# Low parts of weight panels at three borders: from VectorE to GpSimd

### Which function is being tuned?

```python
def _rms_norm(x, g):
    xf = x.astype(jnp.float32)
    y = xf * lax.rsqrt(jnp.mean(xf * xf, axis=-1, keepdims=True) + NORM_EPS)
    return (y * g).astype(x.dtype)
...
        h = h + _rms_norm(m, norm_g[layer, 1])
        f = _squared_relu_mlp(_rms_norm(h, norm_g[layer, 2]), ffn_w1[layer], ffn_w2[layer])
        h = h + _rms_norm(f, norm_g[layer, 3])
```

### What does the change do?

At the three borders GpSimd subtracts for panels 0 to 3 of the next stage: panel 0 after it has summed the squares of the first half, panels 1 to 3 after those of the second half. VectorE drops these four and keeps panels 4 to 6. Both engines wait for the low parts of earlier panels, so that the semaphore still counts in order.

```diff
+        def pool_split(pool, m):
+
+            pool.wait_ge(hi_done, m + 1)
+            pool.wait_ge(lo_done, m)
+            nc.gpsimd.tensor_tensor(ring[:, m % RING, 1], raw[:, m % RING], ring[:, m % RING, 0].bitcast(F32),
+                                    ALU.subtract).then_inc(lo_done, 1)
...
+        def pool_splits(pool, name, s):
+
+            for i in ((0,), (1, 2, 3))[s]:
+                pool_split(pool, BASE[name] + i)
...
                     elif what == "out":
                         out(1, i)
-                    else:
+                    elif i >= 4:
+                        dve.wait_ge(lo_done, BASE[name] + i)
                         dve_split(dve, BASE[name] + i - AHEAD)
...
                         nc.gpsimd.tensor_tensor(part[:, half(s)], xf[:, 0, 0:HT] if 2 * q + c == 1 else part[:, half(s)],
                                                 xf[:, q, half(c)], ALU.add).then_inc(sem("post_part"), 1)
+                pool_splits(pool, "ffn0", s)
             pool_squares(pool, 1)
             pool_post_full(pool, 1)
             for s in range(2):
                 for q in range(3):
                     pool_post_half(pool, 1, s, q)
+                pool_splits(pool, "sgu_in", s)
...
                 nc.gpsimd.tensor_tensor(part[:, half(s)], part[:, half(s)], xf[:, 2, half(s)], ALU.add)\
                     .then_inc(sem("post_part"), 1)
+                pool_splits(pool, "ffn1", s)
```

### What does the profiler show before the change?

One profiled execution on the slowest core, in us unless ns is written; L12 is line 12 of the kernel. 1 busy time (PEld: TensorE's weight loads), 2 busy tenths in 40 slices (PEclk: granted clock), 3 DMA queues, 4 the chain that ended last, 5 costly groups with the idle time before them and its releaser, 6 DMA issues.

```text
span 2107.7 us, 29756 instructions
## 1 busy us (share of the span) xinstructions
PE 2069.0 (98%) x11586; PEld 1740.3 (83%) x11586; DVE 1080.9 (51%) x1733; ACT 823.5 (39%) x1395; POOL 194.1 (9%) x168
## 2 busy tenths in 40 slices
PE   9999899999999999999999999999999999999997
PEld 7887788888888788889888888978888898888887
DVE  7557757343345637527443434837544645344344
ACT  7325545232233533324332322636545336223232
POOL 1001000200002001210210003502000211000000
PEclk9999999999999999999999999999999999999999
DMA  5222003333332322232333322332112322332321
GB/s 194 82 79 71 12 24 107 91 100 99 100 90 81 111 90 82 90 98 71 110 91 99 100 90 80 106 100 75 42 61 71 100 71 90 97 101 93 100 80 40
DMA packets 52051, 182.73 MB, mean 87 GB/s; under 512 B 5872, under 2 KB 8064, under 8 KB 51936
## 3 DMA queue, kind: packets, MB, share of 16 engines
q1 hardware_dynamic: 50112, 173.26, 26.5%
q0 software_dynamic: 1824, 7.85, 1.1%
HBM read 178.99 MB, written 2.10 MB: 86 GB/s over the span
## 4 chain that ended last, share of the span: by engine, by line
PE 89%; DVE 7%; ACT 2%; issue 1%; DMA 0%; SPq 0%; POOL 0%; ACTq 0%; DVEq 0%
PE ps L357 59%; PE ps L1029 5%; PE ps L437 4%; PE ps L1692 3%; PE ps L1614 3%; PE ps L469 2%; PE ps L974 2%; PE ps L1012 2%; PE ps L991 2%; DVE ring L330 1%; PE ps L782 1%; PE ps L1468 1%; DVE acc L555 1%; DVE h L560 1%; DVE xa L569 1%
## 5 line engine op out<-in xcount | busy, mean ns | idle before, releaser
L357 PE MATMUL ps<-xa,ring 128*128 128x512 f32 x3240 | 749.0, 391 | 2.0 <-DVE xa L634 1.0
L357 PEld LDWEIGHTS ps<-xa,ring 128*128 128x128 f32 x3240 | 605.6, 188 | 131.5 <-issue 3.4
L323 ACT ACTIVATE ring<-raw 128x1024 fp32r<-128x1024 f32 x320 | 336.5, 1054 | 489.9 <-PE ps L357 392.3
L330 DVE TENSOR_TENSOR ring<-raw,ring 128x1024 fp32r<-128x1024 f32 x320 | 409.8, 1283 | 208.1 <-ACT ring L323 207.3
L357 PE MATMUL ps<-xb,ring 128*128 128x512 f32 x2208 | 502.6, 389 | 0.0
L357 PEld LDWEIGHTS ps<-xb,ring 128*128 128x128 f32 x2208 | 414.4, 188 | 86.1
L907 DVE TENSOR_TENSOR ffsq<-relu 128x512 f32<-128x512 f32 x96 | 66.4, 691 | 179.2 <-ACT relu L866 179.0
L924 DVE TENSOR_TENSOR acc<-acc,ps 128x512 f32<-128x512 f32 x68 | 46.8, 688 | 196.3 <-PE ps L357 196.3
L866 ACT ACTIVATE relu<-ps 128x512 f32<-128x512 f32 x64 | 38.1, 596 | 183.8 <-PE ps L357 183.7
L1029 PE MATMUL ps<-xa,ring 128*128 128x512 f32 x432 | 108.0, 400 | 0.0
L910 DVE TENSOR_TENSOR xb<-ffsq,xb 128x512 fp32r<-128x512 f32 x96 | 66.5, 693 | 75.9 <-ACT xb L858 75.9
(11 more groups left out here) (358 smaller groups left out, 2077.7 us busy)
## 6 DMA issues: line engine op xcount, KB each, us to landing
raw<-in_stream SPq DMA_DIRECT2D x320, 512.0 KB, 3.5
t<-in_rpb POOLq DMA_DIRECT2D x8, 448.0 KB, 6.5
h<-in_x SPq DMA_DIRECT2D x8, 256.0 KB, 6.4
c_w<-in_cmp_w POOLq DMA_DIRECT2D x4, 512.0 KB, 4.1
out_y<-h SPq DMA_DIRECT2D x16, 128.0 KB, 1.9
cons<-in_con SPq DMA_DIRECT2D x1, 610.0 KB, 8.2
raw<-in_stream SPq DMA_DIRECT2D x2, 256.0 KB, 3.6
wst<-in_w_s POOLq DMA_DIRECT2D x1, 512.0 KB, 5.0
```

The source lines that it names most:

```text
L323: nc.scalar.activation(ring[:, m % RING, 0], raw[:, m % RING], ACT.Copy).then_inc(hi_done, 1)
L330: nc.vector.tensor_tensor(ring[:, m % RING, 1], raw[:, m % RING], ring[:, m % RING, 0].bitcast(F32), ALU.subtract).then_inc(lo_done, 1)
L357: mm = nc.tensor.matmul(bank[:, :], ring[:, n % RING, w, k * P:(k + 1) * P], operand[:, k, xx], start=(start and i == 0 and w == 0 and xx ...
```

### What were the times without the change?

| | |
|---|---|
| time, median of 3 runs | 2111.16 us (2109.61 to 2112.78) |
| time of the profiled execution | 2109.47 us |
| its span | 2107.7 us |
| TensorE (PE) busy | 2069.0 us, 98% |
| VectorE (DVE) busy | 1080.9 us, 51% |
| ScalarE (ACT) busy | 823.5 us, 39% |
| GpSimd (POOL) busy | 194.1 us, 9% |
| granted TensorE clock, mean | 0.996 of full speed |

### What was predicted before the run?

TensorE was taken as the limit (98% busy), now and then waiting at the three borders. About +1 us net from the borders plus 1 us for GpSimd slowed beside VectorE gave 2113 us, range 2110 to 2119.

### Did it help?

The edit hardly moved the run time (+0.35%).

| | before | after |
|---|---|---|
| time, median (14 runs each) | 2110.63 us | 2115.41 us |
| ratio | | 1.0035, 95% interval 1.0027 to 1.0043 |
| time of the profiled execution | 2109.47 us | 2117.97 us |
| its span | 2107.7 us | 2116.2 us |
| TensorE busy | 2069.0 us | 2074.0 us |

The change makes the kernel 0.35% slower; the ratio is worth 7.4 us (0.0035 x 2110.63), the two medians differ by 4.8 us and the spans of the two traces by 8.5 us. The executions after fall into two groups: nine took 2113.9 to 2116.6 us at a mean granted clock of 0.995 or 0.996, five took 2118.0 to 2121.8 us at 0.992 or 0.993, and the profiled one is of the second. VectorE gave away twelve subtractions and was nevertheless busy for 5.3 us more. That is the first line to stop at.

A forecast was written before the change was run, and what follows sets the result against it.

The forecast's parts named there:

- VectorE is relieved of some 4.8 us at each border: At each border VectorE drops four subtractions of about 1.2 us; TensorE's 0.93 us and 0.5 us second-half waits vanish at the first.
- the net loss at 0.3, 0.1 and 0.5 us per border: Later panels minus removed second-half waits: +0.3 us at the first border, +0.1 and +0.5 us at the others.
- 1 us added for GpSimd being slowed beside a busy VectorE: Allowance of 1 us over the kernel for GpSimd running slower while VectorE is busy.
- One subtraction takes 2.84 us on GpSimd: Each 128x1024 subtraction at the borders was put at about 2.84 us, from a 128x896 row of 2486 ns.
- the rival that hung on 3.6 us: At 3.6 us per subtraction, splits lag TensorE: about 2 us more per border, about 2119 us; all slower outcomes 0.31.
- Panel 1's low part comes about 2 us later than VectorE delivered it: First border: low part at 322.3 instead of 320.1 us, TensorE ending the first half about 1.7 us later.
- The likeliest size, 2 us slower: Whole kernel: about +1 us from the borders and 1 us for slowed GpSimd, giving 2113 us; same 0.64.
- the net loss of about 1 us that was summed: Three borders together: VectorE's gain nearly all spent on later panels, leaving about +1 us.
- A range up to 2119 us: Whole kernel: range 2110 to 2119 us, with about 2119 us the result of the 3.6 us case.

### Why was the prediction right in its range and wrong in its size?

The main cause of the slowdown is that GpSimd's subtraction of a panel stops VectorE, and above all that the last of them does so directly ahead of VectorE's second reciprocal, the instruction that opens the second half of the tokens at a border. While GpSimd read two operands from SBUF for 2.4 us, the VectorE instructions with two operands in SBUF that lay beside it were held until it was done: adds of 0.42 us took 2.06 us and low parts of 0.48 us took 2.59 us. The pair of low parts ahead of the reciprocal took 2.73 us instead of 0.89 us, 1.84 us more, and this at each of the three borders: 5.5 us in the two traces. With memsets of about the same length in GpSimd's place, so that the panels were just as late but GpSimd read nothing, the kernel took 2109.70 us, ratio to before 1.0002 (0.9993 to 1.0011), against 1.0035 for the change. Subtractions of the same size added to the unchanged kernel, with results nobody used, made it 17.1 us slower. The Trainium skill, page "SBUF — State Buffer", section "Who interferes with whom", states this: a VectorE instruction with two SBUF inputs contends with a GpSimd instruction that reads SBUF, but not with one that only writes it; the lock is exclusive, and the order of issue decides who blocks. These traces agree: VectorE's add was held beside a subtraction that had started before it and kept its 0.42 us beside the memset.

Point by point:

- *VectorE is relieved of some 4.8 us at each border, so it is early in the second half and TensorE's waits there vanish.* This is the step that failed. The relief was there (four times 1.14 us), but VectorE's second reciprocal came 2.70 us later at the first border, 3.11 and 2.83 us at the others, and TensorE's wait before the last blocks stayed at 1.0 to 1.2 us. Two things stood in the way. The second reciprocal needs the row sum of squares, and TensorE finishes that only behind the late panel 1, so even with memsets, without any hold by the subtractions, it came 0.89 us later at the first border; the relief was spent on waiting for ScalarE, though with memsets TensorE's waits before the last blocks did vanish. And the last hold added 1.84 us at every border. I put the net loss at 0.3, 0.1 and 0.5 us per border; the delays of the reciprocals, 8.64 us together, are as large as the 8.5 us by which the two traces differ.
- *1 us added for GpSimd being slowed beside a busy VectorE.* The contention was thought of, with its main victim the wrong way round: GpSimd's subtractions took 2.37 to 2.53 us, hardly more beside a busy VectorE than beside an idle one (2.40 us), while VectorE paid. The trace of before held the hint: two 128x256 adds of GpSimd took 2.48 us beside one of VectorE's panel subtractions and 1.6 us elsewhere, so one of the two engines does wait for the other.
- *One subtraction takes 2.84 us on GpSimd.* It took 2.40 us in the median. The rate of a 128x896 instruction was too slow a measure, and the rival that hung on 3.6 us did not occur.
- *Panel 1's low part comes about 2 us later than VectorE delivered it, and TensorE is later by 1.7 us at the end of the first half.* Right for the panel: counted from the first reciprocal, TensorE started on it 1.96 us later at the first border, after a wait of 4.03 us (about 2 us at each of the others). Too small for TensorE: it ended the first half 26.19 us after the first reciprocal, before 23.20 us, 3.0 us later. Not foreseen was that the mean granted clock after the wait was 0.59 for 4.2 us, so that twelve matmuls took 2.93 us instead of 1.70 us and the row sum behind them was late as well.
- *The likeliest size, 2 us slower.* The measured ratio is worth 7.4 us. With memsets, that is with the lateness and without the hold, the kernel lost 0.0002 of its time, close to the net loss of about 1 us that was summed. The term that was missing is the hold.
- *A range up to 2119 us.* That 2115.41 us lies in it is in part luck: its upper part stood for GpSimd falling behind TensorE's pace at 3.6 us per subtraction, and what filled it was another cost.

Lateness and hold work together, however. The holds alone do not make the change a loss: with panel 1 given back to VectorE the two remaining holds (3.77 us at the first border) were nearly paid for by three saved subtractions (3.42 us), and the kernel was at 1.0002 of before. In the full change the lateness of panel 1 had already spent VectorE's relief on waiting for ScalarE. The first two holds only filled this waiting (5.34 us with memsets, 1.56 us in the change); the last hold, that of panel 3's subtraction, had no waiting left to fill. One part is not the hold's: at the second border 1.6 us come from a clock that fell after a wait of 2.07 us in the change and did not after 2.08 us with memsets, and why is open.

### What carries over to other kernels?

Before work moves from a busy engine to an idle one, ask which SBUF operands both would read at the same time. Here a GpSimd subtraction held VectorE where it lay beside an instruction with two SBUF operands, and not where VectorE was idle or had an operand in PSUM; a GpSimd memset did not hold it at all. A hold costs the kernel time only where VectorE would not have waited anyway. Moving one subtraction of each border to where VectorE stands still made the kernel 4.2 us faster (2.3 to 6.1 us); moving three more gave all of it back and 7 us besides. In a chain of engines, look for what sets the start of the next phase, here one reciprocal, and add up what the change does to that instruction's start.

### What did the runs show of the hardware?

- GpSimd's 128x1024 subtraction took 2.40 us, 1.97 times VectorE's 1.22 us. The Trainium skill, page "GPSIMD Engine Reference", section "3.1 Elementwise — side-by-side cycle accounting", gives a ratio of 1.96 for an fp32 tensor-tensor add of 2048 elements; the traces agree at 1024.
- Between two such subtractions issued back to back VectorE got exactly one held instruction through: the pair took 5.04 us instead of 4.80 us, and the add and the low part each ended 0.28 us after one of GpSimd's instructions.
- A memset of 128x1024 on GpSimd, 0.95 us, left VectorE's instructions at their usual length (an add 0.42 us).
- In the change TensorE's granted clock fell to a mean of 0.58 to 0.59 over about 4 us after waits of 4.03, 2.07 and 1.95 us; before, around the wait of 0.95 us at the same place of the first border, it stayed at 1.00. Waits of about 2 us were not always followed by a fall: with memsets it stayed at 1.00 after 2.08 us and fell to 0.58 after 1.95 us, and with the unused subtractions it stayed at 1.00 after a wait of 2.38 us at the second border and fell to 0.65 after one of 2.37 us at the third.
